# Third attention layer: sums over later keys gathered by VectorE before TensorE multiplies them

**Profile.** The page is one execution under the profiler, slowest core; times in us unless marked ns, Lnnn a source line. Parts: engine busy times, 40 slices in busy tenths (PEclk is TensorE's granted clock), DMA queues, the critical chain, the costliest instruction groups (busy, mean ns, idle before and its releaser), DMA issues.

```text
span 1199.1 us, 19184 instructions
## 1 busy us (share of the span) xinstructions
PE 1188.1 (99%) x7763; PEld 1019.4 (85%) x7763; DVE 631.9 (53%) x1099; ACT 559.5 (47%) x1071; POOL 415.9 (35%) x295
## 2 busy tenths in 40 slices
PE   8999999999999999999999999999999999999998
PEld 7799879998987778889999888888888888888898
DVE  4587644787577477887370435454442851004434
ACT  5535245535532387886454445454544123344234
POOL 2434331110053255652304323333223553443441
PEclk9999999999999999999999999999999999999999
DMA  8325514557465311002223222212221323323321
GB/s 260 111 71 177 173 36 133 185 170 198 98 130 115 62 36 36 2 2 54 71 71 106 71 71 71 70 40 68 72 71 36 116 95 106 105 88 105 105 71 72
DMA packets 131265, 111.76 MB, mean 93 GB/s; under 512 B 38834, under 2 KB 128048, under 8 KB 131184
## 3 DMA queue, kind: packets, MB, share of 16 engines
q1 hardware_dynamic: 129696, 106.92, 30.7%
q10 hardware_dynamic: 1488, 3.71, 1.4%
HBM read 104.85 MB, written 2.10 MB: 89 GB/s over the span
## 4 chain that ended last, share of the span: by engine, by line
PE 94%; DVE 3%; ACT 2%; DMA 1%; issue 0%; POOL 0%; SPq 0%; ACTq 0%; DVEq 0%
PE banks L1421 43%; PE banks L1410 13%; PE banks L1444 6%; PE banks L1868 4%; PE banks L1886 3%; PE banks L1511 3%; PE banks L2020 3%; PE banks L1849 3%; PE banks L1909 2%; PE banks L2059 2%; PE banks L1982 1%; PE banks L2090 1%; PE banks L1386 1%; PE banks L1581 1%; PE banks L1733 1%; PE banks L1635 1%
## 5 line engine op out<-in xcount | busy, mean ns | idle before, releaser
L672 POOL TENSOR_TENSOR w_lo<-raw,w_hi 128x1024 fp32r<-128x1024 f32 x130 | 325.2, 2522 | 612.3 <-ACT w_hi L775 612.2
L1421 PE MATMUL banks<-act_hi,w_hi 128*128 128x512 f32 x704 | 277.7, 394 | 0.1
L1421 PE MATMUL banks<-act_lo,w_hi 128*128 128x512 f32 x704 | 274.6, 390 | 0.0
L1421 PE MATMUL banks<-act_hi,w_lo 128*128 128x512 f32 x704 | 274.6, 390 | 0.0
L775 ACT ACTIVATE w_hi<-raw 128x1024 fp32r<-128x1024 f32 (+1 forms) x156 | 154.9, 1043 | 124.9 <-PE banks L1421 97.5
L1421 PEld LDWEIGHTS banks<-act_hi,w_hi 128*128 128x128 f32 x704 | 132.4, 188 | 28.2 <-issue 1.4
L1421 PEld LDWEIGHTS banks<-act_lo,w_hi 128*128 128x128 f32 x704 | 132.2, 188 | 28.0
L1421 PEld LDWEIGHTS banks<-act_hi,w_lo 128*128 128x128 f32 x704 | 132.4, 188 | 26.3
L1410 PE MATMUL banks<-w_hi,act_hi 128*128 128x256 f32 x384 | 109.3, 285 | 0.1
L1410 PE MATMUL banks<-w_hi,act_lo 128*128 128x256 f32 x384 | 108.8, 283 | 0.0
L1410 PE MATMUL banks<-w_lo,act_hi 128*128 128x256 f32 x384 | 108.8, 283 | 0.0
(11 more groups left out here) (449 smaller groups left out, 2459.9 us busy)
## 6 DMA issues: line engine op xcount, KB each, us to landing
raw<-w_in SPq DMA_DIRECT2D x32, 1024.0 KB, 5.7
raw<-gla_w_in SPq DMA_DIRECT2D x11, 1024.0 KB, 5.3
raw<-nsa_w_in SPq DMA_DIRECT2D x29, 256.0 KB, 4.5
raw<-nsa_w_in SPq DMA_DIRECT2D x6, 1024.0 KB, 6.6
raw<-gla_w_out SPq DMA_DIRECT2D x4, 1024.0 KB, 6.6
ada_first<-w_ada SPq DMA_DIRECT2D x4, 1024.0 KB, 8.1
raw<-nsa_w_out SPq DMA_DIRECT2D x16, 256.0 KB, 5.1
raw<-w_branch_a SPq DMA_DIRECT2D x4, 1024.0 KB, 5.0
```

Source lines behind the costliest of these rows:

```text
L672: pool.tensor_tensor(w_lo[:, u, k], raw[:, u, k], w_hi[:, u, k].bitcast(F32), ALU.subtract).then_inc(lo_done, 1)
L1421: mm = pe.matmul(b[:], w[:, u, k, m * P:(m + 1) * P], x[:, k, :], start=(k == 0 and n == 0), stop=(k == KT - 1 and n == 2))
```

**Timings so far.**

| what | value |
|---|---|
| time before, median of 3 runs | 1201.03 us |
| profiled execution, its own time | 1200.89 us |
| span of the profiled execution | 1199.1 us |
| TensorE (PE) busy | 1188.1 us, 99% of the span |
| VectorE (DVE) busy | 631.9 us, 53% |
| ScalarE (ACT) busy | 559.5 us, 47% |
| GpSimd (POOL) busy | 415.9 us, 35% |
| share of PE in the chain that ended last | 94% |

**Reference program.**

```python
z = jnp.einsum('bhqd,bhkd->bhqk', qb, kb).astype(jnp.float32) * SB_SCALE
mask = k_pos < q_pos
log_1m_beta = jnp.where(mask, -jax.nn.softplus(z), 0.0)
suffix = lax.cumsum(log_1m_beta, axis=3, reverse=True) - log_1m_beta
w = jnp.where(mask, jnp.exp(jax.nn.log_sigmoid(z) + suffix), 0.0)
outs.append(jnp.einsum('bhqk,bhkd->bhqd', w.astype(vb.dtype), vb))
```

**Change tried.** Before, the sum for key tile 0 had one product for each of the later tiles 1, 2 and 3, and that for key tile 1 one for each of the tiles 2 and 3, each for both parts and both heads. Now VectorE adds the later tiles in f32, column by column: `later2` holds tile 2 plus tile 3 for the queries from tile 2 on, and `later1` holds tile 1 plus `later2` for the queries from tile 1 on. Each total is split into a high and a low part and multiplied once by `minus_r`. For this VectorE has two copies and two additions behind the maxima of groups 1 and 2 and ahead of their splits, and two more splits behind that of group 0; the sums on TensorE are put in another order, with three waits where there was one. The totals lie in memory that is free at that time: in `mix_a`, and for the pairs 6 and 7 in parts of `qh`, `kh` and `vh`.

```diff
@@ -270,6 +270,18 @@
         pool_fix = sb("pool_fix", [P, 4, 16])
         sp_lo = over("sp_lo", [P, 5, S], ln_z, F32R)
         w_z = over("w_z", [P, 5, S], sp_hi)
+
+        def later_parts(name, width, at, last_at, dt=F32R):
+
+            return [over(f"{name}{i}", [P, 2, width], mix_a, dt, at=b)
+                    for i, b in enumerate((mix_a.manual_sbuf_range[0] + 4 * at, last_at))]
+
+        later1_hi = later_parts("later1_hi", 3 * P, 0, qh.manual_sbuf_range[0])
+        later1_lo = later_parts("later1_lo", 3 * P, 6 * P, kh.manual_sbuf_range[0])
+        later1 = later_parts("later1", 3 * P, 6 * P, kh.manual_sbuf_range[0], F32)
+        later2_hi = later_parts("later2_hi", 2 * P, 12 * P, vh.manual_sbuf_range[0])
+        later2_lo = later_parts("later2_lo", 2 * P, 16 * P, vh.manual_sbuf_range[0] + 4 * 4 * P)
+        later2 = later_parts("later2", 2 * P, 16 * P, vh.manual_sbuf_range[0] + 4 * 4 * P, F32)
         pool_u = over("pool_u", [P, KT, S], qh)
         silu_zb = over("silu_zb", [P, KT, S], vh)
         mix_b = over("mix_b", [P, KT, S], ln_z)
@@ -2020,31 +2032,37 @@
                 return pe.matmul(blocks(z_banks, a, st, skip=jt - st), (tri_r if jt == st else minus_r)[:],
                                  blocks((sp_hi, sp_lo)[n], a, jt), start=False, stop=stop, skip_group_check=True)
 
+            def later_sum(a, st, part, p, stop):
+
+                return pe.matmul(blocks(z_banks, a, st, skip=1), minus_r[:], part[p >= 6][:, a], start=False, stop=stop,
+                                 skip_group_check=True)
+
             def head_sums(p):
 
-                pe.wait_ge(sp_ready, 3 * (p + 1))
-                for jt in (3, 2):
-                    for n, part in enumerate((sp_hi, sp_lo)):
-                        pe.matmul(both_heads(z_banks, 2, skip=jt - 2), (tri_r if jt == 2 else minus_r)[:],
-                                  both_heads(part, jt), start=False, stop=(jt == 2 and n == 1), skip_group_check=True)
-                        if jt == 2:
-                            for a in range(2):
-                                source_sum(a, 0, 3, n)
-                for a in range(2):
-                    for n in range(2):
-                        source_sum(a, 1, 2, n)
-                        mm = source_sum(a, 0, 2, n)
+                pe.wait_ge(sp_ready, 5 * p + 3)
+                for part in (sp_hi, sp_lo):
+                    pe.matmul(both_heads(z_banks, 2, skip=1), minus_r[:], both_heads(part, 3),
+                              start=False, stop=False, skip_group_check=True)
+                for n, part in enumerate((sp_hi, sp_lo)):
+                    mm = pe.matmul(both_heads(z_banks, 2), tri_r[:], both_heads(part, 2), start=False, stop=(n == 1),
+                                   skip_group_check=True)
                 mm.then_inc(tri_full, 1)
                 for a in range(2):
                     for n in range(2):
                         source_sum(a, 1, 1, n)
                         source_sum(a, 3, 3, n, stop=(n == 1))
-                        source_sum(a, 0, 1, n)
-                        mm = source_sum(a, 1, 3, n, stop=(n == 1))
-                mm.then_inc(tri_full, 1)
                 for a in range(2):
                     for n in range(2):
-                        mm = source_sum(a, 0, 0, n, stop=(n == 1))
+                        source_sum(a, 0, 0, n)
+                pe.wait_ge(sp_ready, 5 * p + 4)
+                for a in range(2):
+                    for part in (later2_hi, later2_lo):
+                        mm = later_sum(a, 1, part, p, stop=(part is later2_lo))
+                mm.then_inc(tri_full, 1)
+                pe.wait_ge(sp_ready, 5 * p + 5)
+                for a in range(2):
+                    for part in (later1_hi, later1_lo):
+                        mm = later_sum(a, 0, part, p, stop=(part is later1_lo))
                 mm.then_inc(tri_full, 1)
 
             def head_values(p):
@@ -2652,6 +2670,12 @@
                 dve.wait_ge(qk_high, 4 * j + m + 3)
                 dve.tensor_tensor(br_lo[:, 2 * j + m], b, kh[:, j % 2, m].bitcast(F32), ALU.subtract)                    .then_inc(bank_free[2 * ((C_H + 1) % 2) + m], 1)
 
+            def source_split(g):
+
+                link(dve.tensor_copy(group(sp_hi, g), group(ln_z, g)))
+                dve.tensor_tensor(group(sp_lo, g), group(ln_z, g), group(sp_hi, g).bitcast(F32),
+                                  ALU.subtract).then_inc(sp_ready, 1)
+
             for m in range(2):
                 query_low(0, m, bank[2 * (C_H % 2) + m])
             for m in range(2):
@@ -2661,15 +2685,26 @@
 
                     dve.wait_ge(z_full, 3 * p + i + 1)
                     dve.tensor_scalar(group(ln_z, g), group(z_banks, g), CAP, None, ALU.min).then_inc(zc_ready, 1)
-                for i, g in enumerate((1, 2, 0)):
-
-                    if i == 2 and p % 2 == 0 and p < 6:
-                        query_low(p // 2 + 1, 0, bank[0])
+                later = (p >= 6)
+                for i, g in enumerate((1, 2)):
                     dve.wait_ge(l_ready, 3 * p + i + 1)
                     link(dve.tensor_tensor(group(ln_z, g), group(ln_z, g), group(z_banks, g), ALU.max))
-                    link(dve.tensor_copy(group(sp_hi, g), group(ln_z, g)))
-                    dve.tensor_tensor(group(sp_lo, g), group(ln_z, g), group(sp_hi, g).bitcast(F32),
-                                      ALU.subtract).then_inc(sp_ready, 1)
+                source3, source2 = both_heads(ln_z, 3), ln_z[:, 4].rearrange("p (a c) -> p a c", a=2)
+                from2, from1 = later2[later][:], later1[later][:]
+                dve.tensor_copy(from2[:, :, 0:P], source2[:, :, 0:P])
+                link(dve.tensor_tensor(from2[:, :, P:2 * P], source2[:, :, P:2 * P], source3, ALU.add))
+                dve.tensor_copy(from1[:, :, 0:P], ln_z[:, 2:4, 0:P])
+                link(dve.tensor_tensor(from1[:, :, P:3 * P], ln_z[:, 2:4, P:3 * P], from2, ALU.add))
+                for g in (1, 2):
+                    source_split(g)
+                if p % 2 == 0 and p < 6:
+                    query_low(p // 2 + 1, 0, bank[0])
+                dve.wait_ge(l_ready, 3 * p + 3)
+                link(dve.tensor_tensor(group(ln_z, 0), group(ln_z, 0), group(z_banks, 0), ALU.max))
+                source_split(0)
+                for high, low, total in ((later2_hi, later2_lo, from2), (later1_hi, later1_lo, from1)):
+                    link(dve.tensor_copy(high[later][:], total))
+                    dve.tensor_tensor(low[later][:], total, high[later][:].bitcast(F32), ALU.subtract).then_inc(sp_ready, 1)
                 if p % 2 == 0 and p < 6:
                     query_low(p // 2 + 1, 1, bank[1])
                 if p:
```

**Outcome.** The kernel needs nearly the same time, 0.48% more.

The kernel after took 1206.61 us (median of 6 runs, 1206.47 to 1206.88) against 1200.82 us before: 5.8 us slower, ratio 1.0048 with a 95% interval of 1.0036 to 1.0061. The profiled execution has a span of 1204.8 us. One of the six runs of the kernel before took 2348.67 us, for which no trace shows a reason; the other five lie between 1200.57 and 1201.03 us. TensorE has 96 products fewer and now rests; VectorE is busier by 57 us.

The account below looks back on a forecast made before the run. TensorE, never resting in the third layer's attention, was taken as the bound, with VectorE's new work costing only where TensorE waits: 1201.0 - 11 + 3.6 + 14 = about 1207 us, range 1193 to 1212.

Parts of the forecast that it names:

- Products taken away: Third layer's attention sums on TensorE: 24 of a pair's 36 products stay, saving 1.4 us a pair, 11 us in eight.
- The bank wait: Copies and additions ahead of the query split delay the projection needing bank 0: about 1.2 us in three even pairs, 3.6 us.
- The shut-out: VectorE's last-tile and totals' splits fall into GpSimd's subtractions, each losing up to 3 us: about 1.8 us wait a pair, 14 us.
- about as GpSimd began: Kernel before: the last tile's split on VectorE was said to end about when GpSimd began its two subtractions.
- The sum: Whole kernel: 1201.0 - 11 + 3.6 + 14 = about 1207 us.
- The way to the other side: GpSimd's turns miss VectorE's operations or cost them nothing; only the first wait stays: 1201 - 11 + 3.6 gives 1194 us.

**Why the prediction was right.**

The prediction had four steps: products taken away from TensorE, a wait for a bank, a wait because VectorE and GpSimd shut each other out, and their sum. They are read here against starts in the traces of five kernels: the one before, the one after, and the one after with one or two things moved. "GpSimd later" holds GpSimd's two subtractions of each pair back until VectorE's last split of that pair; "query split first" puts the query split, with which VectorE frees a projection's bank in the pairs 0, 2 and 4, ahead of VectorE's new copies and additions; "both" has both. "Lead" is the time from a pair's first projection product to its first sum product, "sums" from there to the next projection product, in us:

| | before | after | GpSimd later | query split first | both |
|---|---|---|---|---|---|
| lead, pairs 0, 2, 4 | 16.43 | 19.14 | 17.85 | 19.12 | 16.43 |
| lead, pairs 1, 3, 5 | 17.06 | 17.06 | 17.06 | 17.05 | 17.06 |
| lead, pairs 6, 7 | 16.44 | 16.88 | 16.43 | 16.87 | 16.44 |
| sums, pairs 0, 2, 4 | 5.33 | 4.05 | 3.94 | 4.06, 5.63, 5.62 | 3.94 |
| sums, pairs 1, 3, 5 | 5.33 | 5.43 | 3.94 | 5.42 | 3.94 |
| sums, pairs 6, 7 | 5.33 | 5.54 | 3.94 | 5.54 | 3.94 |
| whole kernel | 1200.8 | 1206.6 | 1193.8 | 1210.7 | 1189.6 |

**The main cause.** The kernel became 5.8 us slower because VectorE's splits were moved into the stretch in which GpSimd subtracts the next projection's weights, and there the two engines shut each other out: a cast that takes 0.69 us took 2.38, a subtraction of 1.23 us took 3.30, and TensorE waited for them. With GpSimd's two subtractions put behind VectorE's last split, and every added operation kept, the kernel took 1193.79 us: 12.8 us less, and the leads and sums of the table, "after" against "GpSimd later", make up 12.8 us of it. The same wait of GpSimd in the kernel before, where it moves GpSimd by only 1.0 us in pair 2 (5.1 us in the kernel after), left that one at 1200.86 us. So the length of VectorE's added work by itself costs only the smaller part, the 4.2 us that went when the query split was also put ahead of the additions (1189.60 us).

**Products taken away: 11 us predicted, 11.1 measured.** The prediction put a fifth fewer columns and a third fewer products at 1.4 us a pair. With no wait left, the sums fell from 5.33 to 3.94 us, 1.39 us a pair.

**The bank wait: 3.6 us predicted, 3.8 measured, but not a price of its own.** The prediction had the additions hold up the query split, and so the projection that needs its bank, by 1.2 us in three pairs. In pair 2 the projection starts 12.27 us after the pair's first one (725.02 to 737.29) where it started after 10.99 (723.78 to 734.77): 1.28 us, in three pairs 3.8. The prediction counted the later wait from this later start, and so its sum holds. But the wait alone can't be had back: with the query split put ahead of the additions, the lead of those pairs stayed at 19.12 us, because the first sum product waits for the split of key tile 0, and that stands behind the same operations of VectorE in either order. Only once GpSimd was out of the way did the bank wait set the time; removing it then brought 1193.79 to 1189.60 us.

**The shut-out: about 14 us predicted, 13.2 measured.** The prediction put it at 1.8 us of wait ahead of the sums of each of the eight pairs. Against the kernel with both moves, the kernel after loses 2.71 + 0.11 us in each of the pairs 0, 2 and 4, 1.49 in each of 1, 3 and 5, and 0.44 + 1.60 in each of 6 and 7: 8.5 + 4.5 + 4.1 = 17.0 us. Less the 3.8 of the bank wait, that is 13.2; by removal it is the 12.8 us that moving GpSimd gave. By pair it is 1.5 us in six and 2.0 in two. The place is not the predicted one everywhere: in the pairs 1, 3 and 5 the sums start on time (17.06 us, as before) and wait in their midst. And how 1.8 us of wait follows from splits that lose up to 3 us was not worked out. In pair 2 VectorE's split of key tile 0 lost 3.8 us (2.38 + 3.30 where 0.69 + 1.23 is free), of which TensorE waited about 1.4, because VectorE had been ahead of it; in pair 3 that split and the next lost 4.4 us (3.39 + 2.61 where 1.23 + 0.42 is free), for 1.49 of wait. So the mechanism was right, and that the size came out so close is in part luck.

Part of the 57 us by which VectorE is busier is waiting too: with the same 1163 instructions and GpSimd held back, VectorE is busy for 661.8 us and not 688.4. An instruction that is shut out counts as busy.

The prediction read the mechanism from one subtraction of the kernel before, 2.29 us where 0.69 is usual. (It also has the last split before end "about as GpSimd began"; by the rows that split ended at 737.53, 0.93 us behind GpSimd's start, and having begun first it kept its 1.23 us.) The Trainium skill says on the page "SBUF — State Buffer", section "Who interferes with whom": a VectorE instruction with two SBUF inputs, or a cast in a two-port mode, and a GpSimd instruction that reads SBUF exclude each other for a whole instruction, and the one that comes second blocks. The traces agree, though no row names the mode of the cast: GpSimd's first subtraction ran undisturbed for 2.40 us, and VectorE's cast behind it took 2.38 instead of 0.69. GpSimd loses as well: its two subtractions took 5.72 us in pair 3, where two with no VectorE operation from SBUF alone beside them take 4.73 (at 755.52 of the same trace). The query split, which takes one input from PSUM, was not held up in the kernel before in the stretch of GpSimd's two subtractions (736.60 to 742.59); alone it takes 0.68 us:

```profile
737.45 0.69 DVE L2647 SCALAR_TENSOR_TENSOR br_hi<-banks,qh 128x512 fp32r<-128x512 f32 x1
```

**The sum.** 17.0 us of waits less 11.1 us of products is 5.9 us; the medians differ by 5.8. The predicted 1207 us lies 0.4 us off; its terms as written add up to 1207.6, 1.0 off.

**The way to the other side.** The prediction gave 1194 us for a kernel in which GpSimd costs these operations nothing and only the bank wait stays. The kernel after with GpSimd's subtractions held back is that case, and took 1193.79 us.

**What to carry to other kernels.**

Work moved from a full engine to one that is half idle is priced by the stretch it lands in: look there for a neighbour that shuts it out, and for releases that stand behind it in the same queue. Here the change was worth 11 us and cost 17; ordering two things, GpSimd's subtractions behind the splits and the query split ahead of the additions, turned 5.8 us slower into 11.2 us faster. When two waits lie on one chain, the first may cost nothing until the second is gone, so try the removals together as well as singly.

**What the runs showed of the hardware that was not expected.**

With the query split put ahead of the additions, and GpSimd as in the kernel after, TensorE rests once for 2.5 us in each of the pairs 0, 2 and 4. In two of the three the granted clock then fell to a mean of 0.55 over the next 3.3 us, mostly the level of 1.2 GHz, at which 512-column products came 0.42 us apart instead of 0.24. In the kernel after, two rests of about 1.1 us each, with products between them, were not followed by any fall (clock 1.00 in the sums behind them). So the start of the sums stayed where it was, and yet the kernel took 1210.66 us against 1206.61; the slow sums make up the 3.1 us between the two profiled runs, and the rest of the 4 us is not traced. Why pair 0 kept its full clock (1.00) after the same rest stays open.
